# Router logits of three token tiles on 32-column groups of the array, with VectorE summing the weighted router weights

**Profiler page.** How to read it: one execution, slowest core, us unless ns; L and a number is a source line. 1 busy time by engine, 2 the same in 40 slices (tenths; PEclk the granted TensorE clock), 3 DMA queues, 4 the chain that set the end, 5 groups by cost and what they waited for, 6 DMA issues and landing times.

```text
span 1218.0 us, 20126 instructions
## 1 busy us (share of the span) xinstructions
PE 1118.5 (92%) x8142; PEld 845.0 (69%) x8142; DVE 539.4 (44%) x1178; ACT 321.0 (26%) x664; POOL 115.3 (9%) x123
## 2 busy tenths in 40 slices
PE   6999999998999999999399999999999999999940
PEld 5877667656875888887287766766678678888830
DVE  0247367776346211111664726676725541111128
ACT  1232375334111111111121335824421111111110
POOL 0000002131003100000300000213200230000030
PEclk9999999999998999999699999999999999999985
DMA  9592036365407799997840001626660289999853
GB/s 339 197 356 75 22 104 189 113 232 219 173 1 259 261 354 372 363 365 289 286 137 24 1 13 46 193 87 209 226 257 20 90 294 345 376 361 368 322 208 111
DMA packets 72165, 251.52 MB, mean 207 GB/s; under 512 B 9392, under 2 KB 27676, under 8 KB 60828
## 3 DMA queue, kind: packets, MB, share of 16 engines
q1 hardware_dynamic: 55804, 189.40, 43.1%
q0 software_dynamic: 16288, 61.09, 14.8%
HBM read 201.77 MB, written 52.49 MB: 209 GB/s over the span
## 4 chain that ended last, share of the span: by engine, by line
PE 85%; DVE 6%; DMA 5%; issue 2%; ACT 2%; POOL 0%; SPq 0%; DVEq 0%; ACTq 0%
PE PS L1967 19%; PE PS L1567 13%; PE PS L1974 9%; PE PS L1849 6%; PE PS L1734 4%; PE PS L1517 4%; PE PS L1769 3%; PE PS L1659 3%; PE PS L1702 2%; PE PS L1959 2%; PE PS L1618 2%; PE PS L1679 2%; PE PS L1903 2%; DMA ring<-in_cache,idx_i 2%; PE PS L1752 2%
## 5 line engine op out<-in xcount | busy, mean ns | idle before, releaser
L1967 PEld LDWEIGHTS PS<-arena,ring 128*128 128x128 f32 x2048 | 233.4, 192 | 17.1 <-issue 17.1
L1967 PE MATMUL PS<-arena,ring 128*128 128x128 f32 x2048 | 234.1, 275 | 1.8 <-DVE arena L1413 1.7
L1567 PE MATMUL PS<-xt_mem,ring 128*128 128x288 f32 x640 | 157.6, 407 | 0.0
L1567 PEld LDWEIGHTS PS<-xt_mem,ring 128*128 128x128 f32 x640 | 120.8, 190 | 35.9 <-issue 3.2
L1974 PE MATMUL PS<-ring,arena 128*128 128x512 f32 x256 | 114.8, 592 | 0.0
L1436 DVE TENSOR_TENSOR arena<-arena,PS 128x256 f32<-128x256 f32 x32 | 13.5, 421 | 219.2 <-ACT arena L913 219.2
L628 POOL DMA_INDIRECT ring<-in_cache,idx_i x48 | 45.6, 949 | 461.5 <-PE PS L1567 265.2
L1179 DVE STREAM_TRANSPOSE arena<-ring 128x1280 f32<-128x1280 f32 x48 | 70.3, 1493 | 28.1 <-DMA ring<-in_cache,idx_i 25.3
L913 ACT ACTIVATE arena<-PS 128x256 f32<-128x256 f32 x32 | 12.3, 384 | 260.2 <-PE PS L1967 260.2
L1974 PEld LDWEIGHTS PS<-ring,arena 128*128 128x128 f32 x256 | 46.4, 191 | 46.9 <-issue 46.9
L1442 DVE COPY arena<-PS 128x512 f32<-128x512 f32 x32 | 22.1, 692 | 88.7 <-PE PS L1974 88.7
(11 more groups left out here) (331 smaller groups left out, 1568.4 us busy)
## 6 DMA issues: line engine op xcount, KB each, us to landing
ring<-in_w_gate SPq DMA_DIRECT2D x32, 1024.0 KB, 6.8
ring<-in_w_up SPq DMA_DIRECT2D x32, 1024.0 KB, 9.0
ring<-in_w_down SPq DMA_DIRECT2D x32, 1024.0 KB, 8.7
ys<-arena SPq DMA_DIRECT2D x32, 512.0 KB, 9.0
arena<-xs SPq DMA_DIRECT2D x30, 512.0 KB, 9.5
ring<-in_w_in SPq DMA_DIRECT2D x12, 1024.0 KB, 13.3
xs<-zero SPq DMA_DIRECT2D x1, 12288.0 KB, 41.5
ys<-zero SPq DMA_DIRECT2D x1, 4096.0 KB, 51.4
```

Source lines behind the costliest of these rows:

```text
L1567: ins = pe.matmul(PS[:, bank, 0:n], w[:, c, P * j:P * j + P], xT[:, c, lo:lo + n], start=(c == 0), stop=(c == KC - 1))
L1967: ins = pe.matmul(PS[:, 2 + q, C * n:C * n + C], w[:, c, P * (n % 2):P * (n % 2) + P], XET[:, q, c, :], start=(c == 0), stop=(c == KC - 1))
```

**Timings so far.**

| what | before |
|---|---|
| median of 3 runs | 1218.14 us (1214.1 to 1219.39) |
| span of the profiled execution | 1218.0 us |
| time of that execution | its span; no other time of it is recorded |
| TensorE busy | 1118.5 us, 92% of the span |
| VectorE busy | 539.4 us, 44% |
| ScalarE busy | 321.0 us, 26% |
| chain that ended last | TensorE 85%, VectorE 6%, DMA 5% |

**Computes.**

```python
y = jnp.einsum('btm,md->btd', jnp.concatenate([ya, yb, yc], axis=-1), w_out)
...
xp = layer_norm(ALPHA * xp + yp, ln_mix_g[l], ln_mix_b[l])
xs = layer_norm(ALPHA * xs + ys, ln_mix_g[l], ln_mix_b[l])
xp = layer_norm(ALPHA * xp + hier_moe(xp, *moe_w), ln_ffn_g[l], ln_ffn_b[l])

def hier_moe(x, rg_w, rg_b, re_w, re_b, w_gate, w_up, w_down):
    p_group = jax.nn.softmax((xt @ rg_w + rg_b).astype(jnp.float32), axis=-1)    # 4 groups
    g_idx = jnp.argmax(p_group, axis=-1)
    logits_e = (xt @ re_w + re_b).astype(jnp.float32).reshape(-1, N_GROUPS, EXPERTS_PER_GROUP)
    ...                                                                         # top 2 of 4 experts in the group
```

**Change tried.** The router weights are padded from 22 to 32 columns. `logits` makes, for each of the eight steps, three products of 32 x 128, one for each early tile, whose outputs go to partitions 0, 32 and 64 of one bank. The copy becomes one of 96 x 128 and the three transposes become one. VectorE sums the weighted router weights over the eight steps (`WGC`), so `weigh_gains` has one product in place of eight. On ScalarE the fourth tile's square root (`norm(3)`) goes ahead of `lt_copy`. The turn stands between the two halves of the last tile's quarter 1. A mask buffer `PN` moves into a shared area, with one added wait on VectorE.

```diff
-        wr = sb("wr", [P, KC, 22])
+        wr = sb("wr", [P, KC, 32])
...
-        rbias = sb("rbias", [20, 1])
+        rbias = sb("rbias", [32 * EARLY, 1])
...
-        PN = sb("PN", [P, PAIRS * 64])
...
+        PN = take(PAIRS * 64)
...
-        LGT = arena[0:20, 4608:4608 + NTOK]
+        LGT = arena[0:32 * EARLY, 4608:4608 + P]
...
-                def lt_copy(n, lo, hi):
+                def lt_copy():
...
-                    act.activation(LGT[:, lo:hi], PS[0:20, 6, 0:hi - lo], ACT.Identity, bias=rbias[:, 0:1]).then_inc(lt_taken, 1)
+                    act.activation(LGT[:, :], PS[0:32 * EARLY, 6, 0:P], ACT.Identity, bias=rbias[:, 0:1]).then_inc(lt_taken, 1)
...
                 x1_copy(2)
-                lt_copy(0, 0, EARLY * P)
                 norm(3)
+                lt_copy()
                 x1_copy(3)
...
                     dve.wait_ge(new_made, count(l, new_made, 1))
+                    dve.wait_ge(out_stored, count(l, out_stored, 16 * 10))
                     own.link(dve.tensor_tensor(PN[:, :], PS[:, 7, 0:PAIRS * 64], mask_new, ALU.add))
...
                 own.settle()
-                dve.sem_inc(wg_ready, 1)
+                dve.tensor_reduce(WGC, WG.rearrange("p c n -> p n c"), AX, ALU.add).then_inc(wg_ready, 1)
...
-                def logits(n, lo, hi):
+                def logits():
 
                     pe.wait_ge(par_loaded, count(l, par_loaded, 16 * 8))
                     for c in range(KC):
-                        ins = pe.matmul(PS[0:20, 6, 0:hi - lo], wr[:, c, 0:20], xT[:, c, lo:hi], start=(c == 0), stop=(c == KC - 1))
+                        for p in range(EARLY):
+                            ins = pe.matmul(PS[32 * p:32 * p + 32, 6, 0:P], wr[:, c, :], xT[:, c, cols(ORDER[p])], start=(c == 0), stop=(c == KC - 1))
                     ins.then_inc(lt_made, 1)
...
-                def turn_l(n, places_):
-                    pe.wait_ge(lt_taken, count(l, lt_taken, n + 1))
-                    for p in places_:
-                        t = ORDER[p]
-                        ins = pe.transpose(PS[0:rows(t), 3, 32 * p:32 * p + 20], LGT[:, cols(t)], ident[0:20, 0:20])
-                    ins.then_inc(rt_made, 1)
+                def turn_l():
+                    pe.wait_ge(lt_taken, count(l, lt_taken, 1))
+                    pe.transpose(PS[:, 3, 0:32 * EARLY], LGT[:, :], ident[0:32 * EARLY, 0:32 * EARLY]).then_inc(rt_made, 1)
...
-                    for c in range(KC):
-                        ins = pe.matmul(PS[:, 7, 0:40], ones, WG[:, c, :], start=(c == 0), stop=(c == KC - 1))
-                    ins.then_inc(wg_made, 1)
+                    pe.matmul(PS[:, 7, 0:40], ones, WGC, start=True, stop=True).then_inc(wg_made, 1)
...
                 weigh_gains()
-                logits(0, 0, EARLY * P)
-                mix_out(4, [1])
-                turn_l(0, range(EARLY))
+                logits()
+                mix_out(4, [1], range(0, 4))
+                turn_l()
+                mix_out(4, [1], range(4, KC))
                 mix_out(4, [2])
                 pe.wait_ge(m_ready, count(l, m_ready, 1))
```

More of the change, by code:

```diff
@@ L321, in build @@
         WGS = arena[:, xe_at + 5 * D + 320:xe_at + 5 * D + 360]
+        WGC = arena[:, xe_at + 5 * D + 400:xe_at + 5 * D + 440]
         LG = v3(arena[:, xe_at + 5 * D + 360:xe_at + 5 * D + 400], 2)
@@ L408, in load_params @@
             eng.dma_start(rbias[:, :], lay(a["rbias"], l)).then_inc(par_loaded, 16)
-            eng.dma_start(rbias_row[:, :], lay(a["rbias"], l).rearrange("n a -> (a n)").partition_broadcast(P)).then_inc(par_loaded, 16)
+            eng.dma_start(rbias_row[:, :], lay(a["rbias"], l)[0:20, :].rearrange("n a -> (a n)").partition_broadcast(P)).then_inc(par_loaded, 16)
         def load_queries(eng, l):
@@ L882, in x1_copy @@
                                        ).then_inc(x1_taken, 1)
-                def lt_copy(n, lo, hi):
+                def lt_copy():
                     act.wait_ge(par_loaded, count(l, par_loaded, 16 * 8))
-                    act.wait_ge(lt_made, count(l, lt_made, n + 1))
-                    act.activation(LGT[:, lo:hi], PS[0:20, 6, 0:hi - lo], ACT.Identity, bias=rbias[:, 0:1]).then_inc(lt_taken, 1)
+                    act.wait_ge(lt_made, count(l, lt_made, 1))
+                    act.activation(LGT[:, :], PS[0:32 * EARLY, 6, 0:P], ACT.Identity, bias=rbias[:, 0:1]).then_inc(lt_taken, 1)
                 norm(0)
@@ L1831, in _, with mix_out @@
                 pe.wait_ge(wo_loaded, count(l, wo_loaded, 16 * 2))
-                def mix_out(p, quarters=range(1, 4)):
+                def mix_out(p, quarters=range(1, 4), steps=range(KC)):
                     t = ORDER[p]
@@ L1847, in mix_out @@
                             pe.wait_ge(ring_loaded[4], loaded(l, 4, 1))
-                        for c in range(KC):
+                        for c in steps:
                             ins = pe.matmul(PS[0:rows(t), b + n // 2, 256 * (n % 2):256 * (n % 2) + 256], catT[:, c, cols(t)],
@@ L2109 @@
     arr["ln_ffn"] = np.stack([g["ln_ffn_g"], g["ln_ffn_b"]], 1)
-    arr["wr"] = np.concatenate([g["router_group_w"], g["router_expert_w"], g["ln_mix_g"][:, :, None], g["ln_mix_b"][:, :, None]],
-                               2).reshape(L, P, KC, 22)
-    arr["rbias"] = np.concatenate([g["router_group_b"], g["router_expert_b"]], 1)[:, :, None]
+    arr["wr"] = np.concatenate([g["router_group_w"], g["router_expert_w"], g["ln_mix_g"][:, :, None], g["ln_mix_b"][:, :, None],
+                                np.zeros((L, D, 10), np.float32)], 2).reshape(L, P, KC, 32)
+    bias = np.concatenate([g["router_group_b"], g["router_expert_b"], np.zeros((L, 12), np.float32)], 1)
+    arr["rbias"] = np.tile(bias, (1, EARLY))[:, :, None]
     n_rows = g["cache_ckv"].shape[1] * ROWS_PAGE
```

**Estimate beforehand.** The prediction took TensorE to bound the kernel where the change acts; savings on the weighted sum, the logits and the placement's wait sum to 5.3 us per layer, 10.6 us for two, giving 1207.5 us, range 1202 to 1213.5.

**Outcome.** The edit saved 1.1% of the run time.

The changed kernel takes 1205.23 us (median of 4 runs, 1203.15 to 1206.62) against 1217.22 us for the kernel before, run again with it. The ratio is 0.9891 with a 95% interval of 0.9867 to 0.9915: faster by 12.0 us between the medians, and by 13.3 us (10.3 to 16.2) by the ratio. The profiled execution's own time is 1203.15 us, its span 1201.2 us. TensorE is busy for 1103.5 us, 92% of that span, as before.

What follows compares the result with a forecast made beforehand.

Steps and rivals of the forecast that it cites:

- TensorE bounds this part: Weighted sum, logits and quarter 1 of the last tile: waits run through TensorE without a gap, so its savings shorten the kernel.
- The weighted sum of the router weights saves 1.7 us: TensorE's weighted sum: 1.98 us for 16 records becomes about 0.25 us for two, saving 1.7 us.
- The sum over the eight steps that VectorE now makes: VectorE before the first norm: the added sum counts as nothing, since VectorE later waits for TensorE anyway.
- The logits take 2.2 us, between 1.8 and 2.7: TensorE's logits: 5.27 us becomes 2.7 us on two groups at a time, 1.8 us on three; 2.2 us taken, saving 3.1 us.
- The fourth tile's wait for its square root goes: Fourth tile's reciprocal: its 6.97 us wait behind the copy goes; routing starts near 357.4 us, ending before quarter 2.
- the whole 0.5 us wait at the placement: Placement start, 368.12 us, 0.5 us after quarter 2's end: that wait goes.
- The sum is 5.3 us per layer: All counted savings together: 5.3 us per layer, 10.6 us for two layers.
- The clock stays out of the sum: Layer 1's logits took 6.96 us at granted clock 0.81; 1.7 us there left out, as the clock may fall elsewhere.
- The way to a slower kernel: Granted clock falls to half through logits and quarters 1 and 2, adding 7.3 us per layer, ending at 1222 us; slower 0.04.
- The added wait for stores costs nothing: The added wait for stores falls long after they were issued; no cost was counted.

**Why the prediction was right, and where its terms were off.**

The main cause of the faster kernel is that the router logits of three tiles now work side by side on three 32-column groups of TensorE's array: 1.88 us per layer in place of 5.27 us, on an engine that bounds this part of the kernel. With the same products put on one group they took 5.36 us, and the kernel 1213.44 us instead of 1205.23 us. Added alone to the kernel before, the groups cut the time from the weighted sum to the placement of the early tokens from 15.40 us to 11.80 us.

- *TensorE bounds this part, so what it sheds comes off the end.* Right. Each kernel that undid or added one part moved this stretch by what the part costs there. The whole change cut it by 5.89 us per layer at full clock, plus 0.27 us in the placement. Two layers make 12.3 us, and 12.0 us were measured between the medians against 10.6 us forecast. That the two agree to 0.3 us is partly luck: by the ratio the gain is 13.3 us, between 10.3 and 16.2 us, and in the two traces half clock cost 3.5 us more before than after.
- *The weighted sum of the router weights saves 1.7 us.* It saves 1.57 us: one product still takes 0.41 us, not 0.25 us. The sum over the eight steps that VectorE now makes took 0.77 us, and TensorE's output products beside and behind it kept their 10.56 and 10.36 us, so that it cost nothing, as forecast.
- *The logits take 2.2 us, between 1.8 and 2.7.* They take 1.88 us, close to all three groups at full rate: 48 records of 114 ns, divided by three, are 1.82 us. The Trainium skill, "TensorE: Matmul & The Clock Gate", Part 3 on packing small matmuls, gives 2.38 times for three column tiles of 512 columns; here three of 128 float32 columns gave 5.36 / 1.88 = 2.85 times. The direction agrees, and for this shape the measurement decides.
- *The fourth tile's wait for its square root goes, and routing ends before quarter 2 of the last tile does.* Right: routing ended at 362.5 us, and the placement began at 363.51 us without a wait. The forecast counted the whole 0.5 us wait at the placement and no more of the 6.97 us wait, and that was the right size: with the root put back behind the copy the stretch grew by 0.51 us only. Moving the turn back behind quarter 1 cost 0.74 us of the stretch.
- *The sum is 5.3 us per layer.* It was 6.2 us (5.89 and 0.27). The terms that were too small are the logits (by 0.3 us), the turn with its one transpose and the quarters around it (0.4 us, counted as nothing), and a cost that was not seen: the placement's first product shows 0.42 us after a wait against 0.15 us where it follows another, so the wait that went was worth 0.8 us and not 0.5 us.
- *The clock stays out of the sum.* A fair choice. In the two profiled executions half clock in and right after this part cost 4.9 us before and 1.4 us after: 1.7 us in layer 1's logits before, and in layer 0 the dispatch of the tokens to their experts, from the end of the late tiles' logits to the first expert's first product, took 17.2 us before (granted clock 0.80) and 15.4 us after (0.89), where layer 1 took 14.0 us at 1.00 in both. That covers 3.5 of the 4.8 us by which the spans differ more (16.8 us) than the medians (12.0 us). Where the clock falls changes from one kernel's trace to the next, so one pair of traces can't price it.
- *The way to a slower kernel: half clock through the thinner logits and the two quarters.* It did not come. The granted clock was 1.00 through the whole stretch in both layers.
- *The added wait for stores costs nothing.* Right: it took 21 ns in each layer.

What stays open: with the weighted sum alone back on TensorE this part grew by 1.57 us per layer, yet the kernel took 1213.77 us instead of 1205.23 us. Its second expert also started 3.0 us late in the two layers together, and 1.4 us (by the medians) to 2.7 us (by the ratio) are left without a cause; the interval is 2.5 us to either side. With VectorE's sum alone added to the kernel before, the gain was 5.6 us where this part holds 3.1 us; in the profiled executions the rest is a clock that did not fall, and why it did not is not shown.

**What to carry to other kernels.**

Products with 32 output columns took 5.36 us one behind the other on one column group, and three independent sets on groups of their own took 1.88 us, 2.85 times as fast. Price such a change by the rows of the stretch it sits in, then ask what the next engine does: here VectorE's routing had only one microsecond to spare, and without the earlier square root or the earlier turn 0.8 to 1.0 us per layer was given back. And count a wait that goes together with the slower first product behind it (0.42 us against 0.15 us).

**What was not expected of the hardware.**

In two of the experiments, the one with the weighted sum back on TensorE and the one with the column groups alone, the second expert came 1.1 to 2.1 us late in both layers, with no change near it. The second expert's rows are loaded when the last scatter of the late tiles' tokens has landed. In the other profiled kernels (the one before and the changed one among them) that load was issued 3.85 to 3.95 us after the last scatter was; in these two it was 5.25 to 6.1 us after. Layer 0 with the sum back on TensorE, the scatter and load rows of the timeline (start us, us, queue or engine, instruction):

```profile
387.42 0.95 POOL L649 DMA_INDIRECT xs<-X,slot_i  x1 [0.30 <-issue]
```

```profile
393.42 0.81 SPq L522 DMA_DIRECT2D arena<-xs  x2
```

The same two rows with the turn behind quarter 1, where nothing was late:

```profile
387.79 0.95 POOL L649 DMA_INDIRECT xs<-X,slot_i  x1 [0.30 <-issue]
```

```profile
391.67 1.44 SPq L522 DMA_DIRECT2D arena<-xs  x2
```

Between 388 and 393 us the DMA queues hold one packet of the instruction queue q8 in each of the two kernels (its row gives count, MB and share of the 16 engines). The last number of the scatter's row is its time from issue to landing. The sum back on TensorE, then the turn behind quarter 1:

```profile
q8 instruction: 1, 0.02, 2.0%
...
xs<-X,slot_i POOLq DMA_INDIRECT x1, 6.0
```

```profile
q8 instruction: 1, 0.02, 1.8%
...
xs<-X,slot_i POOLq DMA_INDIRECT x1, 3.9
```

The packet comes at 389 us in the first, between 1.6 and 2.6 us after the last scatter was issued, and at 391 us in the second, more than 3.2 us after. Over the eight kernels and both layers the landing was late in all four cases with such a packet within 2.6 us, and in none of the twelve others. The Trainium skill, "Runtime: NRT & Kernel Launch", section Instruction fetch mechanics, says that each engine fetches its next 16 KiB block of instructions through a DMA queue of its own, and that this is mostly hidden. The packet's size here, 0.02 MB, fits that. But a scatter in flight at that moment may have waited behind it. The scatter's own packets, of 4 KB each, fit that: in the twelve other cases the last of them ended 3.5 to 3.6 us after the issue, and in the four late ones the last six or seven started later than that, one behind the other, and ended after 4.8 to 5.6 us. That is still a coincidence in the traces and was not tested by moving the packet. If it holds, adding or taking a few instructions can move a fetch onto a transfer far away and cost one or two microseconds each time.
